# Prompt attention with two pairs of scores in flight for the first three query tiles

## What was changed

For the first 24 pairs each key group's scores are put in one bank, with the compressed scores at column 448 of it; the bank of a group alternates between two for even and odd pairs. Scores of pair y wait for the exponentials of pair y-2 there. At the start the scores, maxima and exponentials of pairs 0 and 1 are issued. Then TensorE issues the scores of pair y+2 behind the transposes of pair y and ahead of the values of pair y-1; VectorE issues the maxima of y+2 behind the normalising of y; ScalarE issues the exponentials of y+2 behind the moves of y. From pair 24 on, the order and the banks are those of before.

```diff
--- before.py
+++ after.py
@@ -979,6 +979,19 @@
         t, r, part = pairs[y]
         return len(keys(t, part)) + part
 
+    short = 24
+
+    def score_banks(y, gr):
+        b = 2 * gr + (y % 2 if y < short else 0)
+        return g.ps[:, b:b + 1, :] if y < short else g.ps[:, b:b + 2, :]
+
+    def scores_of(y, gr, n):
+        return score_banks(y, gr).rearrange("p a n -> p (a n)")[:, 0:n]
+
+    def compressed_of(y, gr):
+        at = 448 if y < short else 768
+        return score_banks(y, gr).rearrange("p a n -> p (a n)")[:, at:at + NCMP]
+
     steps = [(y, a, min(4, 2 * size(y) - a)) for y in range(len(pairs)) for a in range(0, 2 * size(y), 4)]
     of_pair = [[x for x, s in enumerate(steps) if s[0] == y] for y in range(len(pairs))]
     with ExitStack() as ctx:
@@ -1026,8 +1039,10 @@
         def _(pe):
             def scores(y):
                 t, r, part = pairs[y]
-                if y >= 1:
+                if y >= short:
                     pe.wait_ge(expd, 2 * y)
+                elif y >= 2:
+                    pe.wait_ge(expd, 2 * y - 2)
                 ks = keys(t, part)
                 lo, n = ks[0] * P, len(ks) * P
                 over = {len(ks) - 1: causal}
@@ -1039,14 +1054,14 @@
                     m = min(512, n - a)
                     inside = [j for j in over if a <= j * P < a + m]
                     for gr in range(2):
-                        mm = pe.matmul(g.ps[:, 2 * gr + a // 512, 0:m], q[gr], g.kT[f[gr], 1 + part, lo + a:lo + a + m], start=True, stop=not inside)
+                        mm = pe.matmul(scores_of(y, gr, n)[:, a:a + m], q[gr], g.kT[f[gr], 1 + part, lo + a:lo + a + m], start=True, stop=not inside)
                 for a in range(0, n, 512):
                     inside = [j for j in over if a <= j * P < a + min(512, n - a)]
                     for j in inside:
                         for gr in range(2):
-                            mm = pe.matmul(g.ps[:, 2 * gr + a // 512, j * P - a:j * P - a + P], ident, over[j], start=False, stop=(j == inside[-1]))
+                            mm = pe.matmul(scores_of(y, gr, n)[:, j * P:j * P + P], ident, over[j], start=False, stop=(j == inside[-1]))
                 if part == 1:
-                    out = [g.ps[:, 2 * gr + 1, 256:256 + NCMP] for gr in range(2)]
+                    out = [compressed_of(y, gr) for gr in range(2)]
                     for gr in range(2):
                         pe.matmul(out[gr], q[gr], g.kcT[f[gr], 8, :], start=True, stop=False, skip_group_check=True)
                     for gr in range(2):
@@ -1084,12 +1099,15 @@
 
             pe.wait_ge(masks_ready, 1)
             scores(0)
+            scores(1)
             for y in range(len(pairs)):
-                if y + 1 < len(pairs):
+                if short <= y + 1 < len(pairs):
                     scores(y + 1)
                 xs = of_pair[y]
                 for x in xs[0:2]:
                     turn(x)
+                if y + 2 < short:
+                    scores(y + 2)
                 if y >= 1:
                     values(y - 1)
                 for x in xs[2:]:
@@ -1102,15 +1120,13 @@
                 t, r, part = pairs[y]
                 i = 2 * y + gr
                 n = len(keys(t, part)) * P
-                b = 2 * gr
                 act.wait_ge(maxed, i + 1)
                 if y >= 2:
                     act.wait_ge(turned, of_pair[y - 2][-1] + 1)
                 x = prob[part][:, gr, :]
-                s = g.ps[:, b:b + 2, :].rearrange("p a n -> p (a n)")[:, 0:n]
-                a = act.activation(x[:, 0:n], s, ACT.Exp, bias=top[:, i % 4, 0:1], accum_out=total[:, i % 4, 0:1])
+                a = act.activation(x[:, 0:n], scores_of(y, gr, n), ACT.Exp, bias=top[:, i % 4, 0:1], accum_out=total[:, i % 4, 0:1])
                 if part == 1:
-                    a = act.activation(x[:, 640:640 + NCMP], g.ps[:, b + 1, 256:256 + NCMP], ACT.Exp, bias=top[:, i % 4, 1:2],
+                    a = act.activation(x[:, 640:640 + NCMP], compressed_of(y, gr), ACT.Exp, bias=top[:, i % 4, 1:2],
                                        accum_out=total[:, i % 4, 1:2])
                 a.then_inc(expd, 1)
 
@@ -1124,10 +1140,20 @@
                    .then_inc(moved, 1)
 
             act.wait_ge(blank, 2)
-            exponent(0, 0)
-            exponent(0, 1)
+            for y in range(2):
+                for gr in range(2):
+                    exponent(y, gr)
             for y in range(len(pairs)):
                 xs = of_pair[y]
+                if y < short:
+                    for x in xs:
+                        move(x)
+                    for gr in range(2):
+                        if y + 2 < short:
+                            exponent(y + 2, gr)
+                        if y == short - 1:
+                            exponent(short, gr)
+                    continue
                 for gr in range(2):
                     for x in xs[gr:gr + 1]:
                         move(x)
@@ -1142,14 +1168,12 @@
                 t, r, part = pairs[y]
                 i = 2 * y + gr
                 n = len(keys(t, part)) * P
-                b = 2 * gr
                 dve.wait_ge(scored, y + 1)
                 if y >= 2:
                     dve.wait_ge(expd, i - 3)
-                s = g.ps[:, b:b + 2, :].rearrange("p a n -> p (a n)")[:, 0:n]
-                m = dve.tensor_reduce(top[:, i % 4, 0:1], s, AX, ALU.max, negate=True)
+                m = dve.tensor_reduce(top[:, i % 4, 0:1], scores_of(y, gr, n), AX, ALU.max, negate=True)
                 if part == 1:
-                    m = dve.tensor_reduce(top[:, i % 4, 1:2], g.ps[:, b + 1, 256:256 + NCMP], AX, ALU.max, negate=True)
+                    m = dve.tensor_reduce(top[:, i % 4, 1:2], compressed_of(y, gr), AX, ALU.max, negate=True)
                 m.then_inc(maxed, 1)
 
             def weights(y, gr):
@@ -1182,16 +1206,17 @@
             seen = g.gates[:, 0, :].rearrange("p (h c) -> p h c", c=3)[:, :, 0:1]
             dve.tensor_scalar(seen, seen, g.seen, None, ALU.mult)
             dve.drain()
-            maxima(0, 0)
-            maxima(0, 1)
+            for y in range(2):
+                for gr in range(2):
+                    maxima(y, gr)
             for y in range(len(pairs)):
                 for gr in range(2):
                     weights(y, gr)
                 if y % 8 == 1 and y > 8:
                     store(y // 8 - 1)
-                if y + 1 < len(pairs):
+                for z in ([y + 2] if y + 2 < short else [y + 1] if short <= y + 1 < len(pairs) else []):
                     for gr in range(2):
-                        maxima(y + 1, gr)
+                        maxima(z, gr)
             store(7)
```

## What the kernel has to compute

```python
qg = q.reshape(B, QB, NSA_KV, NSA_REP, HEAD_DIM) * (HEAD_DIM ** -0.5)
p = masked_softmax(qg @ kc, cmp_end <= tq)                 # 63 compressed keys
o_cmp = p @ vc
...
p = masked_softmax(qg @ k_sel, k_pos <= q_pos)             # all causal keys
o_slc = p @ v_sel
p = masked_softmax(qg @ win_k, (wp <= tq) & (wp > tq - WINDOW))   # 512 keys
o_win = p @ win_v
o = g[..., 0:1] * o_cmp + g[..., 1:2] * o_slc + g[..., 2:3] * o_win
```

## Baseline

| | us |
|---|---|
| median of 3 runs | 3654.26 |
| lowest, highest | 3649.93, 3655.16 |
| profiled execution, own time | 3652.37 |
| its span | 3650.9 |

### Its profile

One profiled execution on the slowest core, in us unless ns is written; L12 is line 12 of the kernel. 1 busy time (PEld: TensorE's weight loads), 2 busy tenths in 40 slices (PEclk: granted clock), 3 DMA queues, 4 the chain that ended last, 5 costly groups with the idle time before them and its releaser, 6 DMA issues. The chain is left out here.

```text
span 3650.9 us, 64426 instructions
## 1 busy us (share of the span) xinstructions
PE 3422.2 (94%) x26955; PEld 2950.7 (81%) x26955; DVE 1500.6 (41%) x2722; ACT 865.2 (24%) x1625; POOL 643.3 (18%) x433
## 2 busy tenths in 40 slices
PE   8899998998878869999999999999999999999999
PEld 5666667554446649999999998888878999999999
DVE  4565666422466673322232323534424332322322
ACT  2333222011356622211111112433323211111110
POOL 0000000204000004221222223221113321222221
PEclk9999999999799979999999999999999999999999
DMA  2000000303200041211111112111113111111111
GB/s 105 22 20 8 26 14 9 137 22 83 75 1 2 1 167 41 76 58 52 45 40 44 48 35 102 35 54 66 38 75 117 54 50 36 51 35 46 46 40 66
DMA packets 77732, 186.33 MB, mean 51 GB/s; under 512 B 28413, under 2 KB 42557, under 8 KB 75469
## 3 DMA queue, kind: packets, MB, share of 16 engines
q1 hardware_dynamic: 60892, 141.85, 11.2%
q0 software_dynamic: 12272, 40.38, 3.4%
q10 hardware_dynamic: 4352, 1.05, 0.1%
HBM read 159.45 MB, written 27.92 MB: 51 GB/s over the span
## 5 line engine op out<-in xcount | busy, mean ns | idle before, releaser
L196 PE MATMUL ps<-ff_x,ff_wh 128*128 128x384 f32 (+1 forms) x3960 | 774.9, 328 | 0.0
L196 PEld LDWEIGHTS ps<-ff_x,ff_wh 128*128 128x128 f32 x3960 | 668.7, 188 | 0.8
L196 PE MATMUL ps<-ff_x,ff_wl 128*128 128x384 f32 (+1 forms) x2112 | 465.5, 328 | 0.0
L196 PEld LDWEIGHTS ps<-ff_x,ff_wl 128*128 128x128 f32 x2112 | 360.7, 188 | 0.0
L559 DVE TENSOR_TENSOR resid<-resid,ps 128x384 f32 (+1 forms) x240 | 113.2, 527 | 387.7 <-PE ps L196 387.7
L196 PE MATMUL ps<-ff_hh,ff_dh 128*128 128x384 f32 (+1 forms) x1056 | 233.7, 329 | 6.8 <-DVE ff_hl L551 4.6
L196 PE MATMUL ps<-ff_hh,ff_dl 128*128 128x384 f32 (+1 forms) x1056 | 233.5, 329 | 0.0
L196 PE MATMUL ps<-ff_hl,ff_dh 128*128 128x384 f32 (+1 forms) x1056 | 233.2, 329 | 0.0
L546 DVE TENSOR_TENSOR ff_prod<-ff_silu,ps 128x384 f32<-128x384 f32 x132 | 62.3, 526 | 349.6 <-PE ps L196 349.6
L279 POOL TENSOR_TENSOR ff_wl<-ff_w,ff_wh 128x1024 fp32r<-128x1024 f32 x44 | 111.9, 2542 | 500.3 <-ACT ff_wh L422 500.3
L196 PEld LDWEIGHTS ps<-ff_hh,ff_dh 128*128 128x128 f32 x1056 | 180.5, 188 | 8.2 <-DVE ff_hl L551 5.8
(11 more groups left out here) (607 smaller groups left out, 6198.2 us busy)
## 6 DMA issues: line engine op xcount, KB each, us to landing
ff_w<-in_wg SPq DMA_DIRECT2D x44, 512.0 KB, 3.2
ff_w<-in_wu SPq DMA_DIRECT2D x44, 512.0 KB, 3.3
ff_wd<-in_wd POOLq DMA_DIRECT2D x48, 256.0 KB, 3.0
ff_wd<-in_wd POOLq DMA_DIRECT2D x32, 320.0 KB, 3.3
rw_w<-in_w_rwkv SPq DMA_DIRECT2D x14, 512.0 KB, 3.3
ns_past<-in_cache_slc SPq DMA_DIRECT2D x48, 128.0 KB, 2.1
np_w<-in_w_nsa SPq DMA_DIRECT2D x8, 652.0 KB, 8.1
resid<-in_x SPq DMA_DIRECT2D x1, 4352.0 KB, 14.9
```

Source lines behind the costliest of these rows:

```text
L196: mm = pe.matmul(g.ps[:, bank + c, 0:n], w[:, k, :], x[:, o:o + n], start=(first and i == 0), stop=(last and i == 2))
```

## Timing with the edit

Run time stayed within half a per cent, up by 0.42%.

| | before | changed |
|---|---|---|
| median, us (7 runs each) | 3652.6 | 3666.37 |
| lowest, highest | 3648.63, 3655.16 | 3663.21, 3673.5 |
| ratio to before (95% interval) | | 1.0042 (1.0033 to 1.0051) |
| span of the profiled execution | 3650.9 | 3668.1 |
| first maxima to the maxima of pair 24, us of the span | 940.34 to 1043.05: 102.7 | 940.41 to 1057.98: 117.6 |

The change makes the kernel 13.8 us slower by the medians, which is 0.38%; the ratio gives 0.42%, about 15 us. The profiled executions differ by 17.2 us, and 14.9 of these lie in the first 24 pairs. From there to the last maxima of the attention it is 224.8 us before (1043.05 to 1267.8) and 223.8 after (1057.98 to 1281.8). Behind that it is 2383.1 and 2386.3 us, with the same code in both; these 3.2 us are within the spread of 6.5 us between runs of the kernel before, so the loss lies in the first 24 pairs.

A forecast was written before the change was run, and what follows sets the result against it. It took a loop of waits, with no engine full, to set the pace: 9.6 us more for 24 pairs, 2 more for the low clock, 3 to 4 less, about 8 longer, 3662 us; 8 in 10 between 3650 and 3676.

The forecast's parts named there:

- the loop of exponentials: First 24 pairs: TensorE's scores waited for ScalarE's exponentials of the pair before, 3.87 us after an even pair's scores, 4.81 odd.
- another is closed: First 24 pairs: normalise, transpose, scores and maxima of each pair would run in series, with the exponentials waiting beside it.
- The length of the new series: Third query tile: 4.27 us in place of 3.87 for an even pair, about 5.2 in place of 4.81 odd.
- The smaller terms: First two tiles' low clock adds 2 us; stores in VectorE's wait and first two pairs starting together save 3 to 4.
- the sum: First 24 pairs: 0.8 us more for two pairs, 9.6 for 24; with the other terms about 8 us longer, 3662.
- The strongest way to a faster time: Transposes and scores overlap, TensorE's full clock comes a tile earlier: 3645 us; faster by over 0.2% had chance 0.12.
- The stores of finished tiles: They fall into VectorE's new wait; with the first two pairs starting together this saves 3 to 4 us.
- A longer low clock: TensorE's clock could stay low through the third tile: some 10 us more, 3672 us; no chance of its own given.
- thinner work: TensorE's work, less dense in the new order, could hold its clock low through the third tile, some 10 us more.

## Review

### Why the prediction was right, and what it left out

A pair is one head of each key group in one branch, for one query tile of 128 rows; y counts the pairs. The main cause of the 13.8 us is the place of the scores and maxima of pair y+2 in the engines' orders. TensorE had these scores behind the transposes of y, VectorE had their maxima ahead of the normalising of y+1, and so normalising, transposes, scores and maxima of each pair ran one after another while the exponentials, which the change had freed, lay ready. Moving VectorE's normalising ahead of the maxima, and nothing else, took the kernel from 3666.37 to 3622.91 us; moving TensorE's scores ahead of the transposes, and nothing else, to 3615.05 us. Both are below the 3652.6 us of before, with two pairs in flight, the banks and ScalarE's order as in the changed kernel. The lower clock that came with the changed order is a second cause; by subtraction it has 5 to 8 of the 13.8 us.

- **That the loop of exponentials is taken out, and another is closed** (the prediction's first step) was right. VectorE's idle time for exponentials ahead of its reciprocals fell from 24.3 to 0.2 us in the first 24 pairs, and its idle time for scores ahead of the maxima rose from 18.4 to 60.6 us. In a round of the third tile an even pair's exponentials and sums ended at 1048.93 us, and its reciprocal started at 1053.37, behind maxima that had waited 2.35 us for another pair's scores: VectorE's order, and not its data, held it. The Trainium skill says in "PSUM — Partial Sum Buffer", section "Engine vs sequencer instructions", that VectorE's queue is strictly first in, first out, and TensorE's matmuls keep program order; the trace agrees, with that reciprocal, and with 60.6 us of waiting ahead of maxima against 0.2 us ahead of reciprocals.
- **The length of the new series** was predicted as 4.27 us for an even pair and about 5.2 for an odd one, 9.5 us for two, from rows of the old order. At the full clock it measured 9.64 us, and 8.68 to 8.69 us before: right within 0.2 us.
- **The smaller terms** had no working in the prediction: 2 us more for the low clock of the first two tiles, and 3 to 4 us less for the stores and for starting two pairs together. By the maxima, the first two pairs took 5.08 us in place of 7.89, 2.8 less. The other six of the first tile, at the low clock in both kernels, took 26.63 in place of 23.33, 1.1 more for each two, where the sum had 0.8.
- **The strongest way to a faster time**, transposes and scores overlapping, hardly happened: four transposes ran from 1049.88 to 1050.54 us, and the scores' first weights were loaded at 1050.46, after all four transposes' weights and 0.17 us of idle time. Nor did the full clock come a tile earlier: it came at about 1006 us, in place of 992.
- **The stores of finished tiles** were said to fall into the new wait, and did: the maxima that follow a store of 1.72 us waited 0.71 us for their scores, those without one ahead 2.35. With both kernels filled as told below, two pairs of the third tile with a store among them took 9.70 us in the changed order, as those without one, and 9.93 in the old order, against 8.69 without: about 1.2 us saved for a store, of which the 24 pairs have two.
- **The size was short**: 8 us forecast, 13.8 measured, inside the range. The term that was mis-sized is the clock, which the sum left as it had been. A longer low clock stood beside the sum as a rival at some 10 us more. It came true in part: between 1000 and 1034 us the mean granted clock was 0.75, in place of 0.95. With three useless matmuls a pair in TensorE's wait the changed kernel took 3651.92 us, and the kernel before, filled in the same way, 3643.33 us. At about one clock the order alone is worth 6 to 9 us (6.2 by the ratios, 8.6 by the medians), near the 8 of the sum, so 5 to 8 us of the 13.8 are left to the clock. By the profiles the filled stretch of the 24 pairs is 6.9 us longer in the changed order, of the 14.9 without filling. The split is rough: the filling may cost a little itself (two pairs of the third tile took 9.70 and 8.69 us with it, 9.64 and 8.68 without), the two clocks are not quite equal (0.82 and 0.87 up to 992 us, 1.00 and 0.96 behind it), and the moment of the full clock is not set by the order alone (992 us before, 1007 with the old order in the new banks).
- **The clock follows from the order at least in part**: between 941 and 992 us the mean granted clock was 0.51 in the changed kernel, 0.70 with VectorE's normalising moved ahead and 0.93 with TensorE's scores moved ahead, and no work was added in these two (they get through more of it in the window). That thinner work is the way it does so, as the prediction has it, is in part argued: with the filling TensorE was busy 40.3 us of these 51 at 0.82, without it 35.5 at 0.51, but the kernel before was busy 39.70 at 0.50. The Trainium skill, "TensorE: Matmul & The Clock Gate", section "What's actually happening", says that the throttled state is the default and activity releases it; the trace agrees in direction, with 0.82 in place of 0.51 once the filling was added.
- **The new banks** cost nothing: the old order with the new banks took 3651.34 us, ratio 1.0001 (0.9991 to 1.0010).

What stays open: how much of the gain of the two reordered kernels is the full clock's earlier coming. Much of it is not the clock's. With VectorE's normalising moved ahead, the first tile took 23.2 us in place of 31.7 at the same mean clock of 0.52, and at the full clock the third tile took 26.6, against 40.1 in the changed kernel with its waits filled; two pairs of it take 5.99 us, and 6.84 with TensorE's scores moved ahead, in place of 9.64.

### What to carry to other kernels

Looking one step further ahead removes a wait only if the new order closes no other loop through the engines: write down each engine's sequence for one round and follow the chain through it, for work that is ready may stand behind work that waits. One cut in that loop was enough here, on either engine. Put the issue of a later step ahead of what waits in the current one, here scores ahead of transposes, or normalising ahead of maxima. Sum the new chain from durations of the old trace, and give a clock that the order can change a term of its own in the sum, not a place beside it.

### What the runs showed of the hardware that was not expected

- Filling TensorE's waits with work that nobody reads made both orders faster: the changed kernel by 14.5 us (3666.37 to 3651.92), the kernel before to a ratio of 0.9981 (0.9972 to 0.9990).
- In the kernel before, the granted clock stayed at 0.50 from 941 to 992 us although TensorE was busy in 39.70 of these 51 us; with the scores issued first it was 0.93 in the same window at 47.30 us busy.
